# Laying out the state space input inside the chip during stage 1, with its parameters fetched there too

### What is the reference?

```python
z = _rmsnorm(x, g_mix) @ w_in
q, kv, gt, u, mg = jnp.split(z, cuts, axis=-1)     # 1024, 1536, 48, 1024, 4096 columns
...
uf = u.astype(f32).reshape(B, T, SSM_NGROUPS, SSM_GROUP)       # 64 groups of 16 channels
dt = jnp.exp(log_dt.astype(f32))[:, None]
mag = jnp.exp(lr * dt)
ar = mag * jnp.cos(li * dt)
ai = mag * jnp.sin(li * dt)
...
bbr = fr[..., None] * br - fi[..., None] * bim
bbi = fr[..., None] * bim + fi[..., None] * br
xr = jnp.einsum('btgc,gpc->btgp', uf, bbr)
xi = jnp.einsum('btgc,gpc->btgp', uf, bbi)
...
_, _, hr, hi = lax.associative_scan(_cplx_affine_combine, (a_r, a_i, xr, xi), axis=1)
y = (jnp.einsum('btgp,gcp->btgc', hr, c_re.astype(f32))
     - jnp.einsum('btgp,gcp->btgc', hi, c_im.astype(f32))
     + d_skip.astype(f32).reshape(SSM_NGROUPS, SSM_GROUP) * uf)
...
m = jax.nn.sigmoid(mg[:, :, 0]) * ya + jax.nn.sigmoid(mg[:, :, 1]) * yb
```

### What was edited?

In stage 1 u is projected second, ahead of the branch gates and kv. VectorE writes it sorted by the token's place in its chunk of 8, and GpSimd then issues 64 transfers from one on-chip tensor to another that put u into the layout that the pair loop reads: the turns, the store to DRAM, the reload, GpSimd's staging copies and the turns of u in each pair go. The parameters (C, D, B, lambda, the time step, the initial states) and the first three half tiles of merge gate weights are fetched in stage 1, on SyncE's and ScalarE's queues. In stage 2 the parameters are turned at once; the powers of the decay are made by doubling instead of one by one; the copies of C and of the initial states, and the copy of each pair's result, move from VectorE to ScalarE; the input matrix is made for 8 groups first and for 24 later. Six blocks of gate products instead of nine stand before the pair loop, and the first two of the eight output parts have three blocks instead of two. Buffers are placed anew to make room.

```diff
+        job_u = Job(4, KT, plain(w_in, C_U))
+        job_gt = Job(1, 8, halves, joined=True)
         job_kv = Job(6, KT, plain(w_in, C_KV))
-        job_gt = Job(1, 8, halves, joined=True)
-        job_u = Job(4, KT, plain(w_in, C_U))
...
+        UTa_flat = ysT[:, :, :].rearrange("p k n -> p (k n)")
...
-                for n, job in enumerate((job_q[1], job_kv, job_gt, job_u)):
+                for n, job in enumerate((job_q[1], job_u, job_gt, job_kv)):
...
+                for n in range(3):
+                    half_load(sp, gates, n)
+                for r, c in enumerate((c_re, c_im)):
+                    for d in range(2):
+                        sp.dma_start(Cn[:, r, :, d, :], c[0].rearrange("(t g) c p -> (g c) t p", g=8)).then_inc(S("cn_landed"), 16)
...
+                sp.wait_ge(S("cn_landed"), 64)
+                sp.wait_ge(S("d_landed"), 32)
+                sp.wait_ge(S("h0_landed"), 32)
...
+                for s in range(2):
+                    pool.wait_ge(S(f"bank_free{s}"), job_u.base + job_u.n + 1)
+                taps_in = UTa_flat.rearrange("p (t g h a) -> p t g h a", t=8, g=4, h=2)
+                for j in range(8):
+                    for s in range(L):
+                        pool.dma_start(taps_in[s * CH:(s + 1) * CH, :, j // 2, j % 2, :],
+                                       uT[j * CH:(j + 1) * CH, :, s * NCH:(s + 1) * NCH]).then_inc(S("u_spread"), 16)
+                pool.wait_ge(S("u_spread"), 64 * 16)
...
+                for r, b in enumerate((b_re, b_im)):
+                    for h in range(2):
+                        act.dma_start(Bn[h * 64:(h + 1) * 64, r, :, :], b[0].rearrange("(g h) p c -> h p g c", h=2)[h])\
+                            .then_inc(S("bn_landed"), 16)
+                act.wait_ge(S("lam_landed"), 48)
+                act.wait_ge(S("bn_landed"), 64)
...
+                def u_in(i, s):
+                    full(dve, job_u, i, s)
+                    V.tensor_tensor(uT[:, bass.ds(i * 2 + s, 1), :].rearrange("p o n -> p (o n)").rearrange("p (s a) -> p a s", s=L),
+                                    PS[s][:, 0:NT].rearrange("p (a s) -> p a s", s=L), rstd[:, :].rearrange("p (a s) -> p a s", s=L),
+                                    ALU.mult).then_inc(S(f"bank_free{s}"), 1)
...
+        PART_D = (3, 3, 2, 2, 2, 2, 2, 2)
...
-                for t in range(3):
-                    sp.dma_start(u_dram[t * P:t * P + TOK[t]], un[0:TOK[t], t, :]).then_inc(S("u_stored"), 16)
-                sp.wait_ge(S("u_stored"), 48)
-                for part in range(NPART):
-                    if part >= 2:
-                        sp.wait_ge(S("u_staged"), PG * (part - 1))
-                    sp.dma_start(urows[part % 2][0:NCH, :, :], u_dram.rearrange("(a s) c -> a s c", s=L)[:, :, part * PG * 32:(part + 1) * PG * 32])\
-                        .then_inc(S(f"u_landed{part % 2}"), 16)
...
-                    nc.gpsimd.tensor_copy(ust[m % 2][0:NCH], urows[part % 2][0:NCH, :, i * 32:(i + 1) * 32]
-                                          .rearrange("p s (h c) -> p h s c", h=2)).then_inc(S("u_staged"), 1)
...
-                for n, (t, c) in enumerate(u_turns):
-                    if n >= 4:
-                        pe.wait_ge(S(("turned_dve", "turned_act")[n % 2]), n // 2 - 1)
-                    for j in range(4):
-                        tr = nc.tensor.transpose(PS[4 + n % 4][0:TOK[t], j * P:(j + 1) * P], uT[:, 4 * c + j, t * P:t * P + TOK[t]], ident)
-                    tr.then_inc(S("turn_full"), 1)
-                D = dense_pe(pe, gates)
-                D()
...
-                pe.wait_ge(S("cn_landed"), 64)
-                pe.wait_ge(S("turned_dve"), 3)
-                pe.wait_ge(S("turned_act"), 3)
...
-                pe.wait_ge(S("h0_landed"), 32)
...
+                D = dense_pe(pe, gates)
+                for _ in range(6):
+                    D()
                 pe.wait_ge(S("ct_ready"), 1)
...
                     for r in range(2):
-                        nc.tensor.transpose(bank[:, r * P:(r + 1) * P], EB[m % 4][:, r].rearrange("p s c -> p (s c)"), ident)
-                    for h in range(2):
-                        tr = nc.tensor.transpose(bank[:, 256 + h * NCH:256 + (h + 1) * NCH],
-                                                 ust[m % 2][0:NCH, h].rearrange("p s c -> p (s c)"), ident[0:NCH, 0:NCH])
+                        tr = nc.tensor.transpose(bank[:, r * P:(r + 1) * P], EB[m % 4][:, r].rearrange("p s c -> p (s c)"), ident)
                     tr.then_inc(S("turned"), 1)
...
                     outputs_of(part)
-                    D()
-                    D()
+                    for _ in range(PART_D[part]):
+                        D()
...
-                for _ in range(7):
+                act.wait_ge(S("ct_full"), 1)
+                for r in range(2):
+                    for b in range(2):
+                        for h in range(2):
+                            nc.scalar.copy(Ct[h * 64:(h + 1) * 64, r, b * 16:(b + 1) * 16, :],
+                                           PS[4 + 2 * r + b][h * 64:(h + 1) * 64, :].rearrange("p (g h c) -> p g h c", h=2, c=CH)[:, :, h, :])
+                act.wait_ge(S("h0_full"), 1)
+                nc.scalar.copy(H0.rearrange("p r b g -> p (r b g)"), PS[3][:, :]).then_inc(S("ct_ready"), 1)
+                for _ in range(5):
                     D()
...
+                def copy_pair(m):
+                    act.wait_ge(S("e_full"), m + 1)
+                    nc.scalar.copy(ea[:, :, :, m].rearrange("p c r -> p r c"),
+                                   PS[6 + m % 2][:, 0:2 * NCH].rearrange("p (r c) -> p r c", r=2)).then_inc(S("e_copied"), 1)
                 for m in range(GH):
                     act.wait_ge(S("turned"), m + 1)
                     if m >= 2:
                         act.wait_ge(S("e_full"), m - 1)
-                    nc.scalar.copy(UTa[:, m, :], PS[4 + m % 2][:, 256:336])
                     nc.scalar.copy(stg[m % 2], PS[4 + m % 2][:, 0:256]).then_inc(S("e_staged"), 1)
+                    if m >= 2:
+                        copy_pair(m - 2)
                     if m % 2:
                         D()
+                for m in (GH - 2, GH - 1):
+                    copy_pair(m)
...
-                for k in range(1, L):
-                    V.tensor_tensor(tp[:, 7, :], PK[:, 0, k, :], PK[:, 0, 1, :], ALU.mult)
-                    V.tensor_tensor(tp[:, 8, :], PK[:, 1, k, :], PK[:, 1, 1, :], ALU.mult)
-                    V.tensor_tensor(tp[:, 10, :], PK[:, 0, k, :], PK[:, 1, 1, :], ALU.mult)
-                    link(V.tensor_tensor(tp[:, 11, :], PK[:, 1, k, :], PK[:, 0, 1, :], ALU.mult))
-                    V.tensor_tensor(PK[:, 0, k + 1, :], tp[:, 7, :], tp[:, 8, :], ALU.subtract)
-                    link(V.tensor_tensor(PK[:, 1, k + 1, :], tp[:, 10, :], tp[:, 11, :], ALU.add))
-                    if k in (3, 6):
+                for k in (1, 2, 4):
+                    a, ks = [pw4[:, t, 0:k, :] for t in range(4)], slice(1, k + 1)
+                    top_r, top_i = (PK[:, r, k, :].unsqueeze(1).broadcast_to([P, k, GH]) for r in range(2))
+                    V.tensor_tensor(a[0], PK[:, 0, ks, :], top_r, ALU.mult)
+                    V.tensor_tensor(a[1], PK[:, 1, ks, :], top_i, ALU.mult)
+                    V.tensor_tensor(a[2], PK[:, 0, ks, :], top_i, ALU.mult)
+                    link(V.tensor_tensor(a[3], PK[:, 1, ks, :], top_r, ALU.mult))
+                    V.tensor_tensor(PK[:, 0, k + 1:2 * k + 1, :], a[0], a[1], ALU.subtract)
+                    link(V.tensor_tensor(PK[:, 1, k + 1:2 * k + 1, :], a[2], a[3], ALU.add))
+                    if k == 2:
                         D()
...
+                def make_b(gs):
+                    n = gs.stop - gs.start
+                    fr, fi = (tp[:, 14 + r, gs].unsqueeze(2).broadcast_to([P, n, CH]) for r in range(2))
+                    V.tensor_tensor(Bb[:, 0, gs], Bn[:, 0, gs], fr, ALU.mult)
+                    V.tensor_tensor(Bb[:, 1, gs], Bn[:, 1, gs], fr, ALU.mult)
+                    V.tensor_tensor(tb[:, 0, gs], Bn[:, 1, gs], fi, ALU.mult)
+                    link(V.tensor_tensor(tb[:, 1, gs], Bn[:, 0, gs], fi, ALU.mult))
+                    V.tensor_tensor(Bb[:, 0, gs], Bb[:, 0, gs], tb[:, 0, gs], ALU.subtract)
+                    link(V.tensor_tensor(Bb[:, 1, gs], Bb[:, 1, gs], tb[:, 1, gs], ALU.add))
+                make_b(slice(0, 8))
                 D()
...
-                for r in range(2):
-                    for b in range(2):
-                        for h in range(2):
-                            V.tensor_copy(Ct[h * 64:(h + 1) * 64, r, b * 16:(b + 1) * 16, :],
-                                          PS[4 + 2 * r + b][h * 64:(h + 1) * 64, :].rearrange("p (g h c) -> p g h c", h=2, c=CH)[:, :, h, :])
-                dve.wait_ge(S("h0_full"), 1)
-                link(V.tensor_copy(H0.rearrange("p r b g -> p (r b g)"), PS[3][:, :]))
```

(153 more changed lines are left out.)

50 lines of the change are left out of this document (12 added, 38 removed).

### Where does the old version spend its time?

One profiled execution on the slowest core, in us unless ns is written; L12 is line 12 of the kernel. 1 busy time (PEld: TensorE's weight loads), 2 busy tenths in 40 slices (PEclk: granted clock), 3 DMA queues, 4 the chain that ended last, 5 costly groups with the idle time before them and its releaser, 6 DMA issues.

```text
span 2174.1 us, 39080 instructions
## 1 busy us (share of the span) xinstructions
PE 2053.7 (94%) x15964; PEld 1924.6 (89%) x15964; DVE 1071.0 (49%) x1725; ACT 799.9 (37%) x1132; POOL 114.7 (5%) x173
## 2 busy tenths in 40 slices
PE   8999798898897888899999999999999999999997
PEld 6999787787885555599999999999999999999996
DVE  4433487774563344545554444444444444444443
ACT  5222232343343455654434333223322333233344
POOL 1000011000000212200001000000000000000011
PEclk9999898999997999999999999999999999999999
DMA  7645543455356988745645445455545554554443
GB/s 184 201 135 155 136 123 98 124 147 155 90 162 252 375 313 330 284 151 172 213 139 153 142 148 155 133 160 152 154 132 158 155 149 128 154 168 144 140 134 115
DMA packets 554452, 364.74 MB, mean 168 GB/s; under 512 B 68913, under 2 KB 529666, under 8 KB 553506
## 3 DMA queue, kind: packets, MB, share of 16 engines
q1 hardware_dynamic: 472530, 314.00, 47.0%
q10 hardware_dynamic: 80096, 41.25, 7.1%
q0 software_dynamic: 1712, 7.97, 1.1%
HBM read 345.45 MB, written 23.63 MB: 170 GB/s over the span
## 4 chain that ended last, share of the span: by engine, by line
PE 56%; issue 6%; SPq 2%; DMA 1%; DVE 1%; ACT 1%; POOL 1%; POOLq 0%; DVEq 0%; ACTq 0%
PE bank L279 55%; SPq L1284 1%; SPq L1285 1%; DMA arena<-in_cache_kv_dram 0%; POOL ysT L1733 0%; DMA xT<-out_dram 0%; DVE w_lo L255 0%; PE bank L1866 0%; PE bank L1841 0%; ACT w_hi L250 0%; PE bank L2082 0%; PE bank L1832 0%; POOL arena L1743 0%; DVE rstd L2596 0%; PE bank L1800 0%
## 5 line engine op out<-in xcount | busy, mean ns | idle before, releaser
L279 PE MATMUL bank<-hx,w_hi 128*128 128x320 f32 x3072 | 676.3, 309 | 1.5 <-DVE w_lo L255 1.5
L255 DVE TENSOR_TENSOR w_lo<-w_raw,w_hi 128x2048 fp32r<-128x2048 f32 (+2 forms) x222 | 464.0, 2090 | 345.6 <-ACT w_hi L250 345.5
L279 PE MATMUL bank<-act,w_hi 128*128 128x320 f32 x2432 | 537.0, 310 | 3.2 <-DVE w_lo L255 2.4
L279 PEld LDWEIGHTS bank<-hx,w_hi 128*128 128x128 f32 x3072 | 513.8, 188 | 1.9 <-issue 1.8
L250 ACT CAST w_hi<-w_raw 128x2048 fp32r<-128x2048 f32 (+2 forms) x222 | 385.5, 1737 | 318.3 <-PE bank L279 314.4
L279 PE MATMUL bank<-hx,w_lo 128*128 128x320 f32 x1536 | 474.6, 309 | 0.0
L279 PEld LDWEIGHTS bank<-act,w_hi 128*128 128x128 f32 x2432 | 406.0, 188 | 4.6 <-DVE w_lo L255 3.1
L279 PE MATMUL bank<-act,w_lo 128*128 128x320 f32 x1216 | 375.8, 309 | 0.0
L279 PEld LDWEIGHTS bank<-hx,w_lo 128*128 128x128 f32 x1536 | 288.3, 188 | 0.0
L662 PE MATMUL bank<-actr,half_hi 128*128 128x320 f32 x1024 | 239.9, 323 | 20.6 <-DVE half_lo L633 20.3
L279 PEld LDWEIGHTS bank<-act,w_lo 128*128 128x128 f32 x1216 | 228.3, 188 | 0.0
(11 more groups left out here) (395 smaller groups left out, 1777.2 us busy)
## 6 DMA issues: line engine op xcount, KB each, us to landing
arena<-in_cache_kv_dram SPq DMA_DIRECT2D x120, 512.0 KB, 7.1
w_raw<-in_w_gate_dram SPq DMA_DIRECT2D x44, 1024.0 KB, 5.1
w_raw<-in_w_up_dram SPq DMA_DIRECT2D x44, 1024.0 KB, 5.1
w_raw<-in_w_down_dram SPq DMA_DIRECT2D x64, 704.0 KB, 4.7
half_raw<-in_w_in_dram ACTq DMA_DIRECT2D x64, 512.0 KB, 4.5
w_raw<-in_w_in_dram SPq DMA_DIRECT2D x20, 1024.0 KB, 5.1
w_raw<-in_w_glu_dram SPq DMA_DIRECT2D x32, 512.0 KB, 5.0
w_raw<-in_w_out_dram SPq DMA_DIRECT2D x16, 1024.0 KB, 5.8
```

The source lines that it names most:

```text
L255: nc.vector.tensor_tensor(w_lo[s][:, 0:job.kt * job.width], raw[s][:, 0:job.kt * job.width], w_hi[s][:, 0:job.kt * job.width].bitcast(F32) ...
L279: mm = pe.matmul(bank[:, 0:NT], w[s][:, at:at + P], x[:, kk, :], start=first and k == 0 and m == 0, stop=final and k == job.kt - 1 and m == 2)
```

### How fast was the old version?

| what | before |
| --- | --- |
| time, median of 3 runs | 2175.05 us (2174.73 to 2180.3) |
| the profiled execution's own time | 2175.88 us |
| its span in the profile | 2174.1 us |
| TensorE busy | 2053.7 us, 94% |
| VectorE busy | 1071.0 us, 49% |
| ScalarE busy | 799.9 us, 37% |
| GpSimd busy | 114.7 us, 5% |
| mean granted TensorE clock | 0.977 of full speed |

### What did the forecast say?

The prediction took TensorE and the chains that feed it to set the end of the state space stage. Its terms, 22 + 12 - 11 = 23 us less, gave 2152 us, 8 times in 10 between 2138 and 2167.

### What happened to the run time?

The edit saved 1.1% of the run time.

The changed kernel takes 2152.68 us (median of 7 runs, 2149.32 to 2164.06) against 2177.78 us (7 runs, 2173.09 to 2180.82): 25.1 us less, a ratio of 0.9892 with a 95% interval of 0.9876 to 0.9908.

A forecast was written before the change was run, and what follows sets the result against it.

The forecast's parts named there:

- Before the loop: Start of stage 2: six blocks, transposes and short parameter chain take some 32 us, so the pair loop starts 22 us earlier.
- In the loop: Pair loop of stage 2: 64 TensorE turns and VectorE's 0.29 us copy per pair go; 3.0 us a pair becomes 2.6, 12 us.
- Given back behind the scan: Behind the scan, where TensorE has no room: three moved blocks at 3.5 us each cost 10.6 us.
- The transfers of u: Stage 1: GpSimd issues 64 transfers in some 39 us, hidden behind gate and kv products lasting 88 us.
- The strongest way to a slower kernel: Stage 1: transfers complete no faster than one in 2 us, stage ends 40 us late, kernel 2192 us; chance of slower 0.05.

### Why was the prediction right?

The forecast was 2152 us, by 22 us less before the pair loop, 12 less in it and 11 given back behind the scan; measured were 2152.7 us, 25.1 less than before, and in stage 2 23.9 less, 16.6 less and 14.9 more. The direction, the place and the time were right; two terms were mis-sized (4.6 us more gained, 3.9 us more given back) and their errors cancelled. That the time was hit to a microsecond is luck also because the forecast took 23 us from 2175.05 us, where the kernel before measured 2177.8 this time.

**The main cause.** TensorE's stage 2, from its first turn (a transposition) to the turns of the final states, shrinks from 280.2 to 254.4 us, mainly because two waits left TensorE: one at the start of the stage, where parameters and weights were fetched, and one for VectorE at two places of the pair loop. With the parameters and first weights fetched in stage 2 again, TensorE waited 13.5 us instead of 2.8 for its first work, and the kernel took 2164.9 us, 12.2 more than the changed one. With the copy of each pair's result back on VectorE, the loop took 85.7 us instead of 76.8 and the kernel 2165.8 us, 13.1 more (8.7 more in the profiled executions). The two turns of u per pair are worth less: put back, they made the loop 4.4 us longer, and the kernel's 3.6 us are within the spread of its runs.

**Before the loop (22 forecast, 23.9 measured).** The step counted six blocks, the turns and a short chain on parameters that are in place, some 32 us; it was right, and for the reason given: this part took 30.1 us, and TensorE's idle time in it fell from 11.5 to 2.0. The three blocks that moved account for 9.3 us of the 23.9: with nine blocks before the loop instead of six it took 39.4 us. They are moved and not saved. The fetch ahead accounts for 11.6, in the order of the changed kernel, which has nothing else to do meanwhile. What is left, some 3 us, is the turns of u and the shorter chain of powers together; they were not taken apart.

**In the loop (12 forecast, 16.6 measured).** The step said that 64 turns and a 0.29 us copy per pair go, and took 3.0 us a pair to 2.6; it came to 2.5 (76.8 us over 31 distances). The right things were named, but not how they work: the forecast read one full stretch (300 to 320 us) as the whole loop. Where nothing waits, the loop before ran 180 recorded products in 20 us, 24 to a pair, so 2.7 us a pair; the changed one runs 178, 22 to a pair, so 2.5. At 2.7 the old loop would have taken some 83 us. The other 10 or so came from two places where VectorE makes an output matrix (six operations, 4.7 us) in the middle of the loop. The copy of a pair's result waits on VectorE for the pair's multiplication, so the output matrix behind it started only 0.65 us after that multiplication had, and behind the output matrix stands the input matrix of a later pair, which TensorE must turn. Lines in order of time (start, length; in brackets the idle time before), first of the kernel before: multiplication, result copy, start of the output matrix, end of the input matrix, turn; then of the changed kernel: start of the output matrix, the same multiplication.

```profile
328.05 0.44 PE L907 MATMUL bank<-arena,ysT 128*64 128x40 f32 x8
328.55 0.30 DVE L1166 COPY xT<-bank 128x80 f32<-128x80 f32 x1 [1.14 <-PE bank L907]
328.70 0.75 DVE L1185 TENSOR_TENSOR arena<-arena 128x576 f32<-128x576 f32 x1
...
334.28 0.28 DVE L1162 TENSOR_TENSOR ysT<-arena 128x128 f32<-128x128 f32 x1
...
334.67 0.41 PE L894 MATMUL bank<-cst,ysT 128*128 128x128 f32 x2 [1.48 <-issue]
```

```profile
303.56 0.75 DVE L1171 TENSOR_TENSOR mid<-arena 128x576 f32<-128x576 f32 x1
...
305.22 0.44 PE L909 MATMUL bank<-ysT,state_par 128*64 128x40 f32 x8
```

The profile names no releaser for the turn's wait ("issue"), but in all four waits of this kind (6.1 us together) the turn starts 0.1 us after the input matrix is done, and no idle time stands before a multiplication: TensorE did not wait for the bank that the copy frees. TensorE then went on at a granted clock of 0.50 (1.2 GHz). Four stretches of the kernel before show it, two around each of the two places; columns as in the page's view by stretch, the clock the third figure from the end:

```profile
334.00:336.00 2.00, 1.02 (x12) 0.72 (x12) 1.97 (x6) 0.32 (x1) 0.61 (x1) 0.95 0.04 8
...
338.00:340.00 2.00, 2.00 (x15) 1.85 (x15) 1.54 (x6) 0.00 (x0) 0.41 (x1) 0.50 0.00 0
...
364.00:366.00 2.00, 0.89 (x4) 0.58 (x4) 1.93 (x8) 0.00 (x0) 0.00 (x0) 0.50 0.00 0
366.00:368.00 2.00, 2.00 (x15) 1.86 (x14) 1.57 (x5) 0.11 (x1) 0.41 (x1) 0.50 0.00 0
```

With the copy on ScalarE VectorE starts the output matrix 1.66 us ahead of the same multiplication, at both places; its work then costs TensorE 1.1 us each time and the clock stays at 1.00 through the whole loop. With the turns put back and the copy left on ScalarE the loop took 81.2 us, so 12.2 of the 16.6 us went with something else than the turns; the copy put back alone brings 8.9 of them again, and 3.3 us are open. So a term that was priced as work removed was for the larger part a wait removed, and the clock with it. Whether the copy's place in VectorE's order or its 0.29 us of VectorE's time counts was not tested apart; 6.1 of the 7.1 us that TensorE idled in the old loop stand at the two places. The two levels of the clock are those that the Trainium skill gives in "TensorE: Matmul & The Clock Gate" (Part 1: The HAM clock gate), 1.2 and 2.4 GHz; the trace agrees, with 0.27 us for a dense product at 0.50 and 0.14 at 1.00 in the run with the copy on VectorE.

**Given back behind the scan (11 forecast, 14.9 measured).** The forecast took three blocks at 3.5 us, the pace of stage 1's stream. In the output parts they cost 11.2 us of busy time and 3.9 us of waits, most of it (3.7 against 0.3 us) for the rest of the next half tile, the low part of the weights that VectorE makes. The two longest, 1.7 and 1.6 us, stand before the third block of the first two parts, and again VectorE's order explains them: the high part was rounded at 407.4 us, but VectorE made an output matrix until 410.9 before it took the rest (at the second place 424.9 and 426.5). Of the first place, rounding, start of the output matrix, rest, third block:

```profile
406.37 1.05 ACT L694 CAST half_hi<-half_raw 128x1024 fp32r<-128x1024 f32 x1 [2.22 <-DMA half_raw<-in_w_in_dram]
...
406.46 0.75 DVE L1171 TENSOR_TENSOR mid<-arena 128x576 f32<-128x576 f32 x1
...
410.85 1.22 DVE L698 TENSOR_TENSOR half_lo<-half_raw,half_hi 128x1024 fp32r<-128x1024 f32 x1
...
412.12 0.56 PE L727 MATMUL bank<-actr,half_hi 128*128 128x320 f32 x2 [1.74 <-DVE half_lo L698]
```

With the blocks left where they were the kernel took 2145.2 us: this part of the change cost 7.4 us. The forecast counted it as a shift without loss and so missed that the change without it is faster.

**The transfers of u (hidden, as forecast).** GpSimd issued the 64 in 33.3 us, 0.53 us each, where 39 had been reckoned from 0.61; the last started at 178.9 us, with the last kv tile read at 237.6. The strongest way to a slower kernel, one transfer in 2 us, did not come. The Trainium skill says in "Perfetto Trace Analysis" (DMA Instruction — SWDGE) that what the profiler shows of a transfer issued by GpSimd ends when its descriptors are made and not when the data has moved. The trace agrees: 0.53 us of issue each, and a median of 3.2 us to landing.

### What carries over to other kernels?

When a bound engine stops, look at what the engine that feeds it was doing, in that engine's order, and at what held that engine back in turn. A 0.29 us copy that waits for the bound engine delays all that stands behind it: moving it to another engine was worth 8.9 us of the loop, twice the 64 turns that were removed beside it (4.4), because each wait also cost a stretch at half the clock. Fetch in the stage before what the first work of a stage needs; here TensorE stood idle for ten microseconds of transfers at the barrier. Filler work is not free to move: price it where it lands, with the chain that feeds it, and measure it alone; three blocks took 9.3 us in one place and 14.9 in the other.

### What did the hardware show that was not expected?

At the kernel's start TensorE's products ran at half pace for some 25 us in the profile before and some 32 us in the one after, with the same instructions; the granted clock reads 1.00 in both. By stretch, before and then after:

```profile
28.00:32.00 4.00, 4.00 (x29) 3.77 (x27) 3.08 (x7) 3.46 (x7) 0.61 (x1) 1.00 0.65 146
```

```profile
28.00:32.00 4.00, 4.00 (x15) 3.02 (x14) 3.08 (x6) 1.74 (x6) 0.00 (x0) 1.00 0.54 124
```

29 products against 15 in 4 us. With it stage 2 started some 5 us later in the profile after; with the blocks not moved, and the same stage 1, it started at 237.1 us. So executions of the same instructions can differ by such an amount, and lengths of stages are the better witness. Whether the change makes the longer start more likely is open: of the five profiles with u projected second, four show it (stage 2 from 240.8 to 241.9 us) and one does not.

Writing u sorted by place in the chunk, in steps of 160 bytes, took VectorE 802 ns a tile, where the plain write of a kv tile of the same size took 492. The Trainium skill says in "SBUF — State Buffer" (Door 1: The DMA port swizzle, the note on cachelines) that accesses which cross to a new 16-byte line each time pay for it; the direction agrees. VectorE had the room in stage 1, and it cost the kernel nothing that shows.
